# One decoder step on one core: attention in half-array products, with gate products between its groups

**Profile.** How to read it: one execution, slowest core, us unless ns; L and a number is a source line. 1 busy time by engine, 2 the same in 40 slices (tenths; PEclk the granted TensorE clock), 3 DMA queues, 4 the chain that set the end, 5 groups by cost and what they waited for, 6 DMA issues and landing times.

```text
span 935.2 us, 13784 instructions
## 1 busy us (share of the span) xinstructions
PE 854.9 (91%) x5364; PEld 755.5 (81%) x5364; DVE 545.4 (58%) x613; ACT 441.4 (47%) x560; POOL 173.1 (19%) x151
## 2 busy tenths in 40 slices
PE   4999988889979899999999999489999999999990
PEld 4999976557759899999999877467888888888870
DVE  3112156665763333344222542769999999999976
ACT  4222232545553233233223211447788878778853
POOL 0085023321321000000000036141111111210103
PEclk9999999999999999999999999679999999999996
DMA  7422211810101212221221434799999999999953
GB/s 288 142 90 90 90 55 59 304 51 1 46 1 54 108 57 103 107 107 58 102 98 45 172 103 152 284 371 422 386 392 403 393 387 400 399 381 403 342 151 91
DMA packets 35835, 179.74 MB, mean 192 GB/s; under 512 B 3663, under 2 KB 11503, under 8 KB 19502
## 3 DMA queue, kind: packets, MB, share of 16 engines
q1 hardware_dynamic: 30182, 159.22, 44.1%
q0 software_dynamic: 5600, 19.99, 7.7%
q10 hardware_dynamic: 16, 0.03, 0.0%
HBM read 164.65 MB, written 16.89 MB: 194 GB/s over the span
## 4 chain that ended last, share of the span: by engine, by line
PE 84%; DVE 7%; ACT 4%; DMA 2%; issue 2%; POOL 0%; SPq 0%; DVEq 0%; ACTq 0%; POOLq 0%
PE ps L1116 8%; PE ps L1117 8%; PE ps L1118 8%; PE ps L1434 6%; PE ps L1435 6%; PE ps L1436 6%; PE ps L955 4%; PE ps L956 4%; PE ps L957 4%; PE ps L1461 3%; PE ps L1463 3%; PE ps L1462 3%; PE ps L1282 3%; ACT probs L627 2%; PE ps L1422 2%
## 5 line engine op out<-in xcount | busy, mean ns | idle before, releaser
L1920 DVE TENSOR_TENSOR elo<-eraw,ehi 128x2048 fp32r<-128x2048 f32 x96 | 218.0, 2290 | 26.2 <-ACT ehi L794 24.2
L794 ACT ACTIVATE ehi<-eraw 128x2048 fp32r<-128x2048 f32 x96 | 183.0, 1916 | 28.4 <-PE ps L1436 17.2
L1562 DVE TENSOR_TENSOR wlo<-raw,whi 128x2432 fp32r<-128x2432 f32 (+1 forms) x25 | 63.4, 2536 | 153.6 <-ACT whi L546 153.6
L1116 PE MATMUL ps<-xhi,whi 128*128 128x260 f32 x384 | 110.0, 286 | 3.5 <-DVE wlo L1736 3.5
L1117 PE MATMUL ps<-xhi,wlo 128*128 128x260 f32 x384 | 109.5, 285 | 0.0
L1118 PE MATMUL ps<-xlo,whi 128*128 128x260 f32 x384 | 109.4, 285 | 0.0
L1434 PE MATMUL ps<-ehi,xethi 128*128 128x512 f32 x256 | 103.3, 403 | 4.5 <-issue 3.2
L1435 PE MATMUL ps<-ehi,xetlo 128*128 128x512 f32 x256 | 101.2, 395 | 0.0
L1436 PE MATMUL ps<-elo,xethi 128*128 128x512 f32 x256 | 101.2, 395 | 0.0
L546 ACT ACTIVATE whi<-raw 128x2432 fp32r<-128x2432 f32 (+1 forms) x25 | 52.3, 2094 | 90.1 <-PE ps L1118 90.1
L1116 PEld LDWEIGHTS ps<-xhi,whi 128*128 128x128 f32 x384 | 73.6, 192 | 3.7 <-DVE wlo L1736 3.7
(11 more groups left out here) (365 smaller groups left out, 1887.0 us busy)
## 6 DMA issues: line engine op xcount, KB each, us to landing
eraw<-w_gate_in SPq DMA_DIRECT2D x32, 1024.0 KB, 18.1
eraw<-w_up_in SPq DMA_DIRECT2D x32, 1024.0 KB, 18.7
eraw<-w_down_in SPq DMA_DIRECT2D x32, 1024.0 KB, 20.3
raw<-wm_in SPq DMA_DIRECT2D x16, 1216.0 KB, 5.3
raw<-wz_in SPq DMA_DIRECT2D x8, 1024.0 KB, 5.3
raw<-wo_in SPq DMA_DIRECT2D x4, 1024.0 KB, 5.0
h_dram<-hall POOLq DMA_DIRECT2D x5, 416.0 KB, 3.5
f_dram<-hall POOLq DMA_DIRECT2D x5, 416.0 KB, 5.4
```

The source lines that it names most:

```text
L794: ac.activation(ehi[s % 3][:, :], eraw[s][:, :], ACT.Copy).then_inc(ehi_ok, 1)
L1116: pe.matmul(out, cols(whi[s], q), mh, start=k == 0, stop=False)
L1920: ve.tensor_tensor(elo[s % 3][:, :], eraw[s][:, :], ehi[s % 3][:, :].bitcast(F32), ALU.subtract)\
```

**Old kernel.**

| | before |
|---|---|
| time, median of 3 executions | 939.65 us (938.61 to 940.93) |
| profiled execution: time, span | 937.05 us, 935.2 us |
| granted TensorE clock, mean | 0.963 |
| busy: PE, DVE, ACT, POOL | 854.9, 545.4, 441.4, 173.1 us |
| chain that ended last, by engine | PE 84%, DVE 7%, ACT 4%, DMA 2% |

**Task.**

```python
z = x @ w_in     # q 16x64 | k 4x64 | v 4x64 | pooling input 512 | memory query 4x64 | 3 gates x 1024
o_a = sliding_window_attention(rope(q), rope(k), v, sinks)   # 16 heads, 4 kv heads, blocks of 128, window 128
o_b = multiscale_pool(u, w_pool_mix, pool_scale)
o_c = cross_attention(cq, mem_k, mem_v)                      # 4 heads, 256 memory tokens
m = sigmoid(gate0) * (o_a @ wa) + sigmoid(gate1) * (o_b @ wb) + sigmoid(gate2) * (o_c @ wc)
h = layer_norm(alpha * x + m @ wo)
out = layer_norm(alpha * h + moe(h))     # 16 SwiGLU experts, the top 2 of one group
```

**Patch.**

- **Attention on halves.** Keys are no longer kept in copies with one half of the rows set to zero. Scores take 64 rows at a time, and the two heads of a pair use different halves of the array's rows. The value product writes 64 columns of the array at a time, two key/value heads next to each other, into bank 4 instead of bank 6. Bank 4 also holds transposes, so the next group's transposes now wait until the result has been split. A group's heads are two from each of two key/value heads.
- **Mask and maximum.** One instruction for each head masks, scales and takes the maximum with the sink, where one instruction masked four heads and another took the maximum.
- **Gates between groups.** `fill(m)` makes half a gate (8 x 3 matmuls on 260 columns) in bank 6. Fill 0 runs ahead of the groups, fills 1 to 15 after groups 0 to 14, which makes the first gate of all 8 merges from 8 weight pieces of their own, and fills 16 to 19, after groups 16 to 19, make the other two gates of merge 0.
- **Merges.** Merge 0 makes three branches alone, and merges 1 to 7 make two gates and three branches. Weight pieces are cut anew: gates of one merge in one, branches in the other.

```diff
+            def fill(m):
+                half = m % 2
+                if m:
+                    pe.wait_ge(gate_out, m)
+                else:
+                    pe.wait_ge(row_out, 3)
+                pe.wait_ge(lo_split, N_F + m // 2 + 1 if m < EARLY else N_G + 1)
+                out = ps[:, 6, 0:TH]
+                for k in range(KD):
+                    mh, ml = xk(xhi, k)[half], xk(xlo, k)[half]
+                    if m < EARLY:
+                        pe.matmul(out, cols(fhi, k), mh, start=k == 0, stop=False)
+                        pe.matmul(out, cols(flo, k), mh, start=False, stop=False)
+                        last = pe.matmul(out, cols(fhi, k), ml, start=False, stop=k == KD - 1)
+                    else:
+                        last = triple(out, A, (m - EARLY) // 2 * KD + k, mh, ml, k == 0, k == KD - 1)
+                last.then_inc(prod_ps, 1)
...
-                for j in range(GRP):
...
-                    last = pe.matmul(ps[:, j // 2, (j % 2) * 256:(j % 2) * 256 + w], q, k, start=True, stop=True)
+                for j in range(2):
+                    for s in range(2):
+                        rows = slice(64 * s, 64 * s + 64)
...
+                            q, k = z[rows, ZQ + 2 * h + j, b * P:b * P + P], z[rows, ZK + h // 2, k0:k0 + w]
...
+                        last = pe.matmul(ps[:, s, 256 * j:256 * j + w], q, k, start=True, stop=True)
...
                     pe.wait_ge(pt_dve, g)
+                    pe.wait_ge(o_hi, g)
+                    pe.wait_ge(o_lo, g)
...
                 if g + 2 < NGR:
                     scores(g + 2)
-                else:
-                    merge(0, (g + 2 - NGR,), True)
...
-                        last = pe.matmul(ps[:, 6, :], v[:, b - nk + 1 + k, (h // 2) * P:(h // 2) * P + P], pt[:, k, :],
-                                         start=k == 0, stop=k == nk - 1)
+                        for s in range(2):
+                            c = (2 * (h // 2) + s) * HD
+                            last = pe.matmul(ps[64 * s:64 * s + 64, 4, 0:2 * P], v[:, b - nk + 1 + k, c:c + HD],
+                                             pt[:, k, 2 * s * P:2 * s * P + 2 * P], start=k == 0, stop=k == nk - 1)
...
                 sample(g)
+                if fill_after(g) is not None:
+                    fill(fill_after(g))
...
-            merge(0, range(2, 6), True)
...
+            merge_branches(0, True)
             with pe.Fori(1, KD) as i:
-                merge(i)
+                merge_gates(i)
+                merge_branches(i)
...
-                    ve.scalar_tensor_tensor(probs[s][:, :, 0:w], src[:, :, 0:w], SCALE, mask.broadcast_to([P, GRP, w]),
-                                            ALU.mult, ALU.add).then_inc(sc_row, 1)
+                    for j in range(GRP):
+                        c = 8 * (h // 2) + 4 * (j // 2) + 2 * (h % 2) + j % 2
+                        last = ve.tensor_tensor_reduce(probs[s][:, j, 0:w], src[:, j, 0:w], mask, SCALE, prm[:, c:c + 1],
+                                                       ALU.add, ALU.max, stat[:, s, 0, j:j + 1])
+                    last.then_inc(sc_row, 1)
...
-                ve.tensor_reduce(st[:, 0, :], probs[s][:, :, 0:w], AX.X, ALU.max).then_inc(sc_max, 1)
...
+            def gate_split(f):
+                ve.wait_ge(hi_split, N_F + f + 1)
+                if f:
+                    ve.wait_ge(prod_ps, 2 * f)
+                ve.tensor_tensor(flo[:, :], fraw[f % 2][:, :], fhi[:, :].bitcast(F32), ALU.subtract).then_inc(lo_split, 1)
```

More of the change, by code:

```diff
@@ L73, in decoder_step @@
         raw = [at(f"raw{s}", RING + s * SL, [P, MPW]) for s in range(2)]
+        late = [at(f"late{s}", RING + 2 * SL - (2 - s) * 8192, [P, PW]) for s in range(2)]
+        fraw = [at("fraw0", RING + SL, [P, D]), at("fraw1", RING, [P, D])]
+        fhi = at("fhi", RING + SL + 4096, [P, D], F32R)
+        flo = at("flo", RING + 4096, [P, D], F32R)
         whi = [at(f"whi{s}", RING + (2 + s) * SL, [P, MPW], F32R) for s in range(2)]
@@ L135, in decoder_step @@
         urow = at("urow", TAIL + 3072, [P, 512])
-        gate = [at(f"gate{s}", VV + s * 2080, [P, T]) for s in range(3)]
-        mval = at("mval", VV + 6240, [P, T])
+        gate = [None, at("gate1", TAIL + 992, [P, T]), at("gate2", RING, [P, T])]
+        gate0 = [at(f"gate0_{i}", Z + i * 2080 if i < 4 else CON + 4 * (C_COS if i == 4 else C_SIN) if i < 6
+                    else ML + i * 2080, [P, T]) for i in range(KD)]
+        mval = at("mval", VV, [P, T])
         wohi = at("wohi", X, [P, KD, D], F32R)
@@ L200, in decoder_step @@
         eraw = [at(f"eraw{s}", offset, [P, PW]) for s, offset in enumerate(
-            [RING + SL, RING, HALL + 20480, VV, HALL, HALL + MR] + [X + s * MR for s in range(6)])]
+            [RING + 2 * SL - MR, RING + 2 * SL - 2 * MR, HALL + 20480, VV, HALL, HALL + MR] + [X + s * MR for s in range(6)])]
         assert (ZP + 3 + 2 * KD) % 2 == 1
@@ L293, in decoder_step, with four, sinks @@
         NGR = len(groups)
-        MEM_ORDER = (0, 2, 1, 3)
+        def four(x):
+            return x.rearrange("p (s j) -> p s j", s=2)
+        def sinks(x, h):
+            p, j = h // 2, 2 * (h % 2)
+            return x[:, 8 * p:8 * p + 8].rearrange("p (s j) -> p s j", s=2)[:, :, j:j + 2]
         def narrow(g):
@@ L312, in decoder_step, with fill_after, wm_parts @@
         M_OUT = M_PV + 1
-        HALF_A = NKT + 2, NKT + 3
+        SPLIT_A = NKT + 3
         LAST = M_OUT + 1
-        N_V, N_M, N_G = ZP, ZP + 1, ZP + 3
+        EARLY = 2 * KD
+        FILLS = EARLY + 4
+        def fill_after(g):
+            return g + 1 if g < EARLY - 1 else g if g >= EARLY else None
+        def wm_parts(i):
+            return a["wm"][2 * i, :, D:MPW], a["wm"][2 * i + 1, :, 0:3 * D - MPW], a["wm"][2 * i + 1, :, 3 * D - MPW:MPW]
+        N_V, N_M, N_F = ZP, ZP + 1, ZP + 3
+        N_G = N_F + KD
         N_O = N_G + 2 * KD
@@ L380, in _, with gate_piece @@
                 piece(N_M + j, a["wmem"][j], PW)
-            for j in range(2):
-                piece(N_G + j, a["wm"][j], MPW)
+            def gate_piece(f):
+                n = N_F + f
+                sp.wait_ge(hi_split, n - 1)
+                sp.wait_ge(lo_split, n - 1)
+                sp.dma_start(fraw[f % 2][:, :], a["wm"][2 * f, :, 0:D]).then_inc(raw_in[n % 2], 16)
+            gate_piece(0)
+            gate_piece(1)
             sp.wait_ge(piece_used, N_M + 2)
@@ L413, in _, with merge_pieces @@
             sp.dma_start(o["new_pool_sample"][:, PST - 1, :], urow[PST:PST + NS, :]).then_inc(rows_sent, 16)
+            gate_piece(3)
             sp.wait_ge(kt_ps, 4)
             half_cache(cm_k, ck, 1, cm_in[1])
+            for f in range(4, KD):
+                gate_piece(f)
             sp.wait_ge(sw_ps, 4)
             half_cache(cm_v, cv, 1, cmv_in)
[L418 to L424, removed]
+            def merge_pieces(i):
+                one, two, three = wm_parts(i)
+                n = 2 * i + N_G
+                if i:
+                    sp.wait_ge(hi_split, n - 1)
+                    sp.wait_ge(lo_split, n - 1)
+                sp.dma_start(late[1][:, 0:MPW - D], one).then_inc(raw_in[1], 16)
+                sp.dma_start(late[1][:, MPW - D:2 * D], two).then_inc(raw_in[1], 16)
+                if i:
+                    sp.wait_ge(hi_split, n)
+                    sp.wait_ge(lo_split, n)
+                sp.dma_start(late[0][:, 0:14 * P], three).then_inc(raw_in[0], 16)
+            sp.wait_ge(prod_ps, EARLY)
+            for i in range(KD):
+                merge_pieces(i)
             for j in range(4):
-                piece(N_O + j, a["wo"][j], PW)
+                n = N_O + j
+                sp.wait_ge(hi_split, n - 1)
+                sp.wait_ge(lo_split, n - 1)
+                sp.dma_start(late[n % 2][:, :], a["wo"][j]).then_inc(raw_in[n % 2], 16)
             sp.wait_ge(m_hi, KD)
@@ L659, in sample @@
                     ac.wait_ge(mkt_ps, 1)
[L660 to L663, removed]
+                    ac.activation(mkt[:, :, :], ps[:, 3, :].rearrange("p (t m) -> p t m", t=2), ACT.Copy).then_inc(mkt_out, 1)
                 if i < NKT:
@@ L688, in sample_exps, with arrived, first_split, filled @@
                                   scale=SCALE, accum_out=sstat[0:32, 3:4]).then_inc(sm_act, 1)
[L690 to L696, removed]
-                    else:
[L698 to L701, removed]
+            def arrived(n):
+                return 16 * (n // 2 + 1) + (8 * (n - N_G + 2) if n >= N_G and n % 2 and n < N_O else 0)
+            def first_split(j):
+                n, w = N_G + j, (2 * D, 14 * P)[j]
+                ac.wait_ge(raw_in[n % 2], arrived(n))
+                if j == 0:
+                    ac.wait_ge(kt_ps, NKT)
+                else:
+                    ac.wait_ge(sm_ps, 3)
+                ac.activation(whi[n % 2][:, 0:w], late[n % 2][:, 0:w], ACT.Copy).then_inc(hi_split, 1)
+            def gate_split(f):
+                n = N_F + f
```

(182 more changed lines are left out.)

107 lines of the change are left out of this document (35 added, 72 removed).

**Outcome.** The edit saved 2.5% of the run time.

The changed kernel takes 913.94 us, median of 4 executions (910.77 to 915.09), against 939.22 us before on the same chip: a ratio of 0.9747, 95% interval 0.9726 to 0.9769 (the quotient of the two medians, 0.973, lies in it). The profiled execution took 910.77 us.

What follows compares the result with a forecast made beforehand. TensorE was taken to set the pace in the merges and, with fills, to have 7.2 us of work per attention group, VectorE not limiting. 939.65 - 55 (merges) + 15 (attention) = 900 us, range 884 to 923.

Steps and rivals of the forecast that it cites:

- Merges: Merge stage behind attention: TensorE alone sets the pace; 1,344 of 1,728 matmuls stay, 157 us instead of 212, 55 us less.
- Attention: Attention's 20 groups: 7.2 us of TensorE work and 0.6 us of leftover waits each, first fill ahead; about 15 us longer.
- Fills in the waits: Gate work in attention: 20 half products of 24 matmuls, 2.8 us each, within 7.2 us of TensorE work a group.
- Halves: Scores and value product in attention: half-array pairs overlap only partly, about 1.1 us each, from 1.73 and 1.95.
- VectorE: VectorE in attention: loses the 1.22 us maximum, masks in four of about 0.41 us; near 4.5 us a group, not the limit.
- The way to the other side: Attention: halves don't overlap, shared bank adds 0.5 us wait a group, fills add in full: 66 us, 951 us; slower 0.04.

**Why the prediction was right, and where its sizes were off.**

The main cause of the 25 us is that gate products were taken out of the merge stage, in which every matmul is paid in full, and put into attention, in which they are paid in part. Behind attention 1,344 matmuls are left of 1,728: 384 fewer, 46 us at 0.120 us each. The 4.5 us that TensorE waited between its last value product and the merges are gone too, because the last fill (half a gate between two groups) runs there. Together the stretch from the end of attention's work to the last merge went from 212 us to 161 us: 51 us less. Attention with its fills became 25 us longer (307.2 to 332.6 us). The rest of the kernel is the same to 0.7 us.

What the move is worth by itself is an estimate. With 420 of the 480 matmuls of the fills left out the merge stage began 39.4 us earlier, and with the same left out of a kernel without half-array products 42.3 us earlier (340.5 to 298.1 us): 0.094 to 0.101 us each. At that price the 384 cost 36 to 39 us in attention, against the 51 us that they saved behind it, so the move is worth 12 to 15 us. Half-array products are worth 5 to 6 us: with the whole array put back the kernel was still 18 us faster than before (918.96 us, ratio 0.9807, interval 0.9778 to 0.9836). The few us that are left would lie with the fused mask and maximum, the other bank and the new order of the heads; no run took these out, so that share is not shown.

- **Merges: 55 us less was forecast, 51 measured.** The direction and the mechanism were right; the term was too large by 4 us. The forecast had 45 us of matmuls, at 0.117 us each, and 10 us of waits and slow clock that would go; measured were 46 and 5. The price came from 86 records in a window of 10 us, but each record lasts 0.28 us and some of the 86 had begun before the window: the chain has them 0.120 us apart, and 1,344 x 0.120 = 161 us is what was measured.
- **Attention: 15 us more was forecast, 25 measured.** This is the mis-sized term, and what it left out is the clock. From the first fill to the last the forecast amounts to some 157 us: 20 groups with 7.2 us of TensorE's work and 0.6 us of waits. Measured were 168.3 us, in which TensorE waited for 10.3 us (12 forecast) and was busy for 158.0 (144 forecast). The mean granted clock was 0.91 there, which by (1 - clock) times length took 15 us; without it the work would be 143 us, by this estimate. So work and waits were sized well, and a slow clock, put at nothing, makes up the miss. Attention before had 0.95 of 150.3 us, 7.5 us by the same sum. Loading one weight piece three groups earlier shortened one slow stretch by 3.4 us, and the kernel by about 3 us (ratio 0.9715 to the kernel before, against 0.9747, at the edge of the noise); what opens that stretch stays open.
- **Fills in the waits: only in part.** Of the 50 us of TensorE time in the 420 matmuls that one run left out, 39 came back as time. TensorE waited 12.2 us in attention with the whole fills and 17.4 us without those matmuls, and another 2.8 us ahead of the merges, so waits hold 8 of the 11 us that cost nothing; the rest of the fills is paid in attention as it had been in the merges.
- **Halves: the step was sized well, its worth was not.** About 1.1 us was forecast for scores and for values, because a pair was thought to overlap in part. The steps measured 1.06 and 1.01 us, but for another reason, so the size was hit by luck: pairs start 6 to 8 ns apart and overlap whole, and about 0.2 us go at the switch between whole and half array. The forecast had halves pay for half of the fills (1.5 of 2.8 us in each group). With the same columns on the whole array both steps took 1.73 us, and attention ended only 8 us later: TensorE was busy for 172.9 us instead of 160.3, but waited 7.6 us instead of 12.2, and its clock was 0.97 instead of 0.91, which is 5.4 us lost instead of 15.5. With the fills thinned out halves brought attention forward by 5 us.
- **VectorE: right in size, not quite in its part.** Mask with maximum was forecast at four times 0.41 us and measured at four times 0.40, and VectorE is busy for 4 us a group. But in the groups in which it also splits a gate piece it is the limit: there TensorE waits for that split, 5.8 us in six fills.
- **The way to the other side** (951 us, halves not overlapping, the shared bank putting a wait into each group, fills added in full) did not come: the wait for the bank now shared by transposes and values shows up once, with 1.4 us, and 11 of 50 us of the fills cost nothing.

**What to carry to other kernels.**

Work moved out of a stage that one engine fills is worth its full time there, to be set against what it costs where it goes: thin the moved work out and look how far the stage's end moves. Here 39 of 50 us stayed, and 11 cost nothing. Before a step on TensorE is counted as saved, look at the granted clock and the waits of the stage with and without it: here two steps got shorter by 40%, some 23 us in all by estimate, and the end of the stage moved by 8.

**What the runs showed of the hardware.**

- **Half-array products go with a lower clock.** With only the use of the array changed, the granted clock of attention was 0.91 with halves and 0.97 on the whole array, and with thin fills 0.87 and 0.95. Over the whole span it was 0.952 to 0.956 in the four executions of the changed kernel and 0.965 to 0.971 in the four on the whole array. The windows from 220 to 250 us stood at 0.83 in the changed kernel and at 1.00 on the whole array; just ahead of the fall, at 224 us, TensorE had waited 1.2 us for VectorE. With the products of one half first, only one of these three windows stood at 0.83, but attention as a whole at 0.90. The Trainium skill says in "TensorE: Matmul & The Clock Gate", part 1, that the clock has two levels and that activity releases the throttle; the trace agrees that each slow stretch runs at the lower level, with matmuls 0.22 us apart where they are 0.12 otherwise. That the clock falls with half-array products is what these runs add; why it does was not tried. TensorE waits more with halves (12.2 against 7.6 us), but waits alone do not account for it: the kernel before, all on the whole array, waited 17.7 of 150.3 us in attention and stood at 0.95.
- **A second half starts ahead of earlier work.** With four records of one half ahead of four of the other in the program, the records still began in pairs, 12 to 14 ns apart; with eight ahead of eight, overlap was partly lost (1.55 against 1.09 us): four records began alone, 0.11 us apart, then eight at about half that distance, then four alone. The records do not name their half, so this is read from their starts.
- **A switch between whole and half array costs about 0.2 us.** The first sample products behind a value product took 0.98 us behind halves and 0.79 behind the whole array. The Trainium skill has it in "TensorEngine Tiling (Array Packing)", Key Properties, that a change of tiling mode drains TensorE; the trace agrees, with these 0.2 us.
